# Three waits of a two-block transformer kernel: the first norm's sum, the load of x, the SSM's constants

## The diff under test

There are three parts. First norm: VectorE adds the four quarters of the squares and then halves the result twice, down to one column of 256, and TensorE sums that one column instead of sixteen; ScalarE squares the last quarter in one instruction instead of four. VectorE's first split now stands between these adds and the variance, and each of the other two behind a low part instead of ahead of a scaling. out_a: VectorE's wait for the load of x moves from ahead of the first walk to the first residual addition. SSM constants: the operations that stood between sc and sc_out are cut into steps that the hooks of sc_out's first 18 slabs call, on VectorE one step for about each slab, on ScalarE the three later functions in the sixth slab.

```diff
         def norm(n):
             if n == 0:
-                for k in range(KC):
-                    if k % 4 == 0 or k > 12:
-                        pe.wait_ge(norm_sq, k // 4 + 1 if k < 12 else k - 8)
-                    op = sums(0, (sq0,), k, k == 0, k == KC - 1)
+                pe.wait_ge(S("sq_sum"), 1)
+                op = sums(0, (sq0,), 0, True, True)
...
             act.wait_ge(loads[f"x{q}"], 16)
-            if q < 3:
-                A(sq0[:, 4 * q:4 * q + 4, :], x[:, 4 * q:4 * q + 4, :], ACT.Square).then_inc(norm_sq, 1)
-            else:
-                for k in range(12, KC):
-                    A(sq0[:, k, :], x[:, k, :], ACT.Square).then_inc(norm_sq, 1)
+            A(sq0[:, 4 * q:4 * q + 4, :], x[:, 4 * q:4 * q + 4, :], ACT.Square).then_inc(norm_sq, 1 if q < 3 else 4)
...
         A(trg[:, 0, :], V("log_dt"), ACT.Exp).then_inc(S("s_act"), 1)
-        act.wait_ge(S("s_dve"), 1)
-        A(trg[:, 2, :], trg[:, 2, :], ACT.Exp).then_inc(S("s_act"), 1)
-        A(trg[:, 3, :], trg[:, 3, :], ACT.Sin).then_inc(S("s_act"), 1)
-        A(trg[:, 4, :], trg[:, 4, :], ACT.Sin).then_inc(S("s_act"), 1)
+
+        def recurrence(slot):
+            if slot == 11:
+                act.wait_ge(S("s_dve"), 1)
+                A(trg[:, 2, :], trg[:, 2, :], ACT.Exp).then_inc(S("s_act"), 1)
+                A(trg[:, 3, :], trg[:, 3, :], ACT.Sin).then_inc(S("s_act"), 1)
+                A(trg[:, 4, :], trg[:, 4, :], ACT.Sin).then_inc(S("s_act"), 1)
         for i in range(4):
-            walk(Q_SCOUT + 3 * i, 12, split)
+            walk(Q_SCOUT + 3 * i, 12, split, recurrence if i == 0 else None)
             squares(2, i)
...
             for s in range(3):
-                if between is not None:
-                    between(s)
                 scaled(n, w, s)
                 if s > 0:
                     low_of(n, s - 1)
+                    if between is not None:
+                        between(s)
             return hook
...
         ts(dnh[:, 0:1], V("dn_norm"), 0.5, None, ALU.mult).then_inc(setup, 1)
+        for q in range(1, 4):
+            dve.wait_ge(norm_sq, q + 1)
+            link(tt(sq0[:, 0:4, :], sq0[:, 0:4, :], sq0[:, 4 * q:4 * q + 4, :], ALU.add))
+        link(tt(sq0[:, 0:2, :], sq0[:, 0:2, :], sq0[:, 2:4, :], ALU.add))
+        tt(sq0[:, 0, :], sq0[:, 0, :], sq0[:, 1, :], ALU.add).then_inc(S("sq_sum"), 1)
+        split(0, 0, POOL_NONE)
         variance(0)
...
         for gi in range(4):
-            if gi == 0:
-                dve.wait_ge(loads["xback"], 16)
 
             def out(half):
+                if gi == 0 and half == 0:
+                    dve.wait_ge(loads["xback"], 16)
                 into_x(G_OUTA + gi, Q_OUTA + 2 * gi + 2, gi, half, xacc, xacc)
...
-        dve.wait_ge(S("s_act"), 1)
-        link(tt(R[2], R[0], are, ALU.mult))
-        link(tt(R[1], R[0], aim, ALU.mult))
...
-        restart()
-        mods(0, 32)
-        link(stt(norm_g[:, :], mod[:, 16:32], 1.0, V("mix"), ALU.add, ALU.mult))
-        link(tt(norm_g[:, :], norm_g[:, :], V("final1"), ALU.mult))
+
+        def recurrence(step):
+
+            if step == 1:
+                dve.wait_ge(S("s_act"), 1)
+                link(tt(R[2], R[0], are, ALU.mult))
+                link(tt(R[1], R[0], aim, ALU.mult))
...
+            elif step == 7:
+                link(ts(R[3], R[1], 3.1415925, -3.1415925, ALU.min, ALU.max))
+                ts(R[4], R[3], 0.5, None, ALU.mult).then_inc(S("s_dve"), 1)
+            elif step == 17:
+                dve.wait_ge(S("s_act"), 4)
+                nc.vector.tensor_copy(mag[:, :], R[2])
+                ts(freq[:, :], R[1], 1 / two_pi, None, ALU.mult)
...
+            elif step == 33:
+                mods(0, 32)
+            elif step == 35:
+                link(stt(norm_g[:, :], mod[:, 16:32], 1.0, V("mix"), ALU.add, ALU.mult))
+                link(tt(norm_g[:, :], norm_g[:, :], V("final1"), ALU.mult))
+
         for i in range(4):
             restart()
             tiles_at = beside(T_SCOUT + 6 * i, ADA_SCOUT)
...
             def hook(slot):
                 tiles_at(slot)
+                recurrence(24 * i + slot)
                 if i >= 2 and slot == 7:
                     accumulate(2, i)
             walk(Q_SCOUT + 3 * i, 12, split, hook, pool=POOL_NONE, tail=out)
```

More of the change, by code:

```diff
@@ L1936, in _ @@
-        link(stt(norm_g[:, :], mod[:, 16:32], 1.0, V("mix"), ALU.add, ALU.mult))
-        link(tt(norm_g[:, :], norm_g[:, :], V("final1"), ALU.mult))
+        def recurrence(step):
[3 more added lines that the diff above has]
+                link(tt(R[1], R[0], aim, ALU.mult))
+            elif step == 3:
+                link(ts(R[5], R[1], 1 / two_pi, MAGIC, ALU.mult, ALU.add))
+                link(ts(R[5], R[5], -MAGIC, None, ALU.add))
+            elif step == 5:
+                for cw in (c1, c2, c3):
+                    link(stt(R[1], R[5], -cw, R[1], ALU.mult, ALU.add))
+            elif step == 7:
[5 more added lines that the diff above has]
+                ts(freq[:, :], R[1], 1 / two_pi, None, ALU.mult)
+                link(tt(R[5], R[4], R[4], ALU.mult))
+                link(ts(R[6], R[5], -2.0, 1.0, ALU.mult, ALU.add))
+            elif step == 19:
+                link(tt(R[5], R[5], R[2], ALU.mult))
+                link(ts(R[7], R[2], -1.0, None, ALU.add))
+                link(stt(R[5], R[5], -2.0, R[7], ALU.mult, ALU.add))
+            elif step == 21:
+                link(tt(R[7], R[2], R[3], ALU.mult))
+                link(tt(R[0], are, are, ALU.mult))
+                link(tt(R[1], aim, aim, ALU.mult))
+            elif step == 25:
+                link(tt(R[0], R[0], R[1], ALU.add))
+                link(nc.vector.reciprocal(R[0], R[0]))
+            elif step == 27:
+                link(tt(R[1], R[5], are, ALU.mult))
+                link(tt(R[2], R[7], aim, ALU.mult))
+                link(tt(R[1], R[1], R[2], ALU.add))
+            elif step == 29:
+                link(tt(R[1], R[1], R[0], ALU.mult))
+                link(tt(R[2], R[7], are, ALU.mult))
+                link(tt(R[5], R[5], aim, ALU.mult))
+            elif step == 31:
+                link(tt(R[2], R[2], R[5], ALU.subtract))
+                link(tt(R[2], R[2], R[0], ALU.mult))
+            elif step == 33:
[3 more added lines that the diff above has]
+                link(tt(norm_g[:, :], norm_g[:, :], V("final1"), ALU.mult))
```

## The computation

```python
def first_block(x, norm_w, ...):
    h = x
    for layer in range(DEPTH):
        hn = rmsnorm(h, norm_w[layer])
        if layer % 2 == 0:
            h = h + hybrid_layer(hn, ...)        # ends with concatenate([y_a, y_b]) @ w_out
        else:
            h = h + shortconv_layer(hn, ...)     # ends with (y * silu(z)) @ w_out
    return rmsnorm(h, final_norm_w)

def s5_branch(u, a_re, a_im, log_dt, b_re, b_im, ...):
    dt = jnp.exp(log_dt.astype(f32))[:, None]
    mag = jnp.exp(dt * a_re)
    abar_re = mag * jnp.cos(dt * a_im)
    abar_im = mag * jnp.sin(dt * a_im)
    den = a_re * a_re + a_im * a_im
    p_re = abar_re - 1.0
    f_re = (p_re * a_re + abar_im * a_im) / den
    f_im = (abar_im * a_re - p_re * a_im) / den
    ...

def second_block(x, c, ...):
    ...
    mod = c_act @ w_ada[l] + b_ada[l]
    ...
```

## The kernel as it stood

| what | us |
|---|---|
| median of 3 runs | 3213.08 (3209.61 to 3220.91) |
| the profiled execution's own time | 3211.97 |
| its span in the trace | 3210.2 |
| TensorE matmuls busy | 3039.9 (95% of the span) |
| VectorE busy | 2139.4 (67%) |
| ScalarE busy | 1503.2 (47%) |
| GpSimd busy | 430.2 (13%) |

### Profiler output for the unedited kernel

The page is one execution under the profiler, slowest core; times in us unless marked ns, Lnnn a source line. Parts: engine busy times, 40 slices in busy tenths (PEclk is TensorE's granted clock), DMA queues, the critical chain, the costliest instruction groups (busy, mean ns, idle before and its releaser), DMA issues.

```text
span 3210.2 us, 51647 instructions
## 1 busy us (share of the span) xinstructions
PE 3039.9 (95%) x17606; PEld 2598.6 (81%) x17606; DVE 2139.4 (67%) x3016; ACT 1503.2 (47%) x2167; POOL 430.2 (13%) x187
## 2 busy tenths in 40 slices
PE   7999999998999999999898999998998999999998
PEld 7888888887877888888786767677787788888887
DVE  5666666665568888888777777775678654334345
ACT  3444444444334444444444666664544444444443
POOL 0111011111000000000000000000002444444443
PEclk9999999999999999999998999998999999999999
DMA  5443434434457788778674444455776775555554
GB/s 192 144 131 127 135 128 133 136 132 137 134 195 253 291 303 297 277 280 326 240 245 160 146 150 146 156 175 166 241 272 219 254 261 186 180 187 181 187 177 164
DMA packets 172690, 629.41 MB, mean 196 GB/s; under 512 B 19224, under 2 KB 20376, under 8 KB 171808
## 3 DMA queue, kind: packets, MB, share of 16 engines
q1 hardware_dynamic: 164736, 601.45, 54.8%
q10 hardware_dynamic: 7840, 26.45, 2.4%
HBM read 615.22 MB, written 12.60 MB: 196 GB/s over the span
## 4 chain that ended last, share of the span: by engine, by line
PE 61%; issue 27%; DVE 6%; ACT 3%; DMA 2%; DVEq 0%; SPq 0%; POOL 0%; ACTq 0%; POOLq 0%
PE gemm L521 36%; PE gemm L523 18%; ACT wh L950 2%; DVE wl L1484 2%; PE side L653 1%; DMA raw<-in_stream 1%; PE side L660 1%; PE side L544 1%; PE side L665 1%; DVE ada_b L1801 0%; DVE cc L1489 0%; DMA xacc<-in_x 0%; DVE smx L1742 0%; ACT Sb L1097 0%; DMA vec<-in_vec 0%
## 5 line engine op out<-in xcount | busy, mean ns | idle before, releaser
L521 PE MATMUL gemm<-xs,wh 128*128 128x512 f32 x5120 | 1867.7, 406 | 73.7 <-DVE stage L1489 16.5
L1484 DVE TENSOR_TENSOR wl<-raw,wh 128x1024 fp32r<-128x1024 f32 x811 | 1037.4, 1283 | 798.2 <-ACT wh L950 776.8
L950 ACT ACTIVATE wh<-raw 128x1024 fp32r<-128x1024 f32 x939 | 987.6, 1058 | 1048.1 <-PE gemm L523 987.7
L523 PE MATMUL gemm<-xs,wl 128*128 128x256 f32 x5120 | 1439.8, 281 | 0.0
L521 PEld LDWEIGHTS gemm<-xs,wh 128*128 128x128 f32 x5120 | 967.6, 189 | 342.6 <-issue 69.8
L523 PEld LDWEIGHTS gemm<-xs,wl 128*128 128x128 f32 x5120 | 973.1, 190 | 1.5 <-issue 1.0
L521 PE MATMUL gemm<-hid,wh 128*128 128x512 f32 x2368 | 857.0, 404 | 40.8 <-DVE wl L1484 10.2
L523 PE MATMUL gemm<-hid,wl 128*128 128x256 f32 x2368 | 668.9, 282 | 0.0
L521 PEld LDWEIGHTS gemm<-hid,wh 128*128 128x128 f32 x2368 | 449.5, 190 | 160.2 <-issue 36.4
L523 PEld LDWEIGHTS gemm<-hid,wl 128*128 128x128 f32 x2368 | 449.2, 190 | 0.1
L1413 POOL TENSOR_TENSOR wl<-raw,wh 128x1024 fp32r<-128x1024 f32 x128 | 334.7, 2619 | 417.4 <-ACT wh L950 411.9
(11 more groups left out here) (373 smaller groups left out, 1964.5 us busy)
## 6 DMA issues: line engine op xcount, KB each, us to landing
raw<-in_stream SPq DMA_DIRECT2D x940, 512.0 KB, 3.7
ada_a<-in_ada SPq DMA_DIRECT2D x144, 512.0 KB, 4.9
ada_b<-in_ada SPq DMA_DIRECT2D x48, 512.0 KB, 5.1
stash<-stage ACTq DMA_DIRECT2D x12, 512.0 KB, 2.9
att<-stash ACTq DMA_DIRECT2D x8, 384.0 KB, 4.1
stash<-stA ACTq DMA_DIRECT2D x6, 512.0 KB, 5.1
x<-in_x SPq DMA_DIRECT2D x4, 512.0 KB, 7.1
xacc<-in_x ACTq DMA_DIRECT2D x1, 2048.0 KB, 8.7
```

What stands on the lines that cost most here:

```text
L521: mm(G[n][:, :], wh[:, slot, at:at + P], xk, start=first, stop=False, skip_group_check=True)
L523: op = mm(G[n][:, T:2 * T], wl[:, slot, at:at + P], xk[:, 0:T], start=False, stop=last, skip_group_check=True)
L950: A(wh[:, slot, :], raw[:, slot, :], ACT.Copy).then_inc(hi_ready, 1)
L1484: tt(wl[:, slot, :], raw[:, slot, :], wh[:, slot, :].bitcast(F32), ALU.subtract).then_inc(lo_ready[slot], 1)
```

## Measured

Change in run time: -0.86%.

| | before | after |
|---|---|---|
| median of four runs (lowest to highest), us | 3213.18 (3209.61 to 3220.91) | 3184.7 (3183.9 to 3191.12) |
| ratio after to before | | 0.9914 (0.99 to 0.9927) |
| the profiled execution's own time, us | 3211.97 | 3185.38 |

The account below looks back on a forecast made before the run. With TensorE busy for 95% of the span, only its standstills counted: 6.9 + 7.5 + 10.8 = 25.2 us, from 3213 to 3188 us, range 3182 to 3199.

Parts of the forecast that it names:

- First norm: At the start: VectorE's adds replace most matmul sums, column ready near 14.0 us, sums end near 15.0; 6.9 us less.
- Wait for x: At out_a's start: TensorE's 6.2 us wait goes and it restarts warm, worth 1.8 us; 7.5 of 8.0 us counted.
- SSM constants: Before sc_out: TensorE's 10.2 us wait goes, plus 1.6 for half clock, 1 us taken off; 10.8 us less.
- the one 5 us window that I priced: At out_a, 790 to 795 us: 3.6 us of TensorE's work ran at clock 0.50, worth 1.8 us.
- The feared loss of lead: In sc_out: VectorE's work per slab fits under TensorE's 2.8 us, but with no lead at first; 1 us taken off.
- the strongest way to no gain: In sc_out: 18 slabs each wait 0.7 us, eight at half clock cost 2.3 us extra; 31 us together, near 3219.

## Review

### Why the prediction was right

It forecast 25.2 us less, from 3213 to 3188; measured were 3184.7 us, 28.5 less by the medians and 26.6 by the two traces. The main cause is that TensorE, which sets the time with 95% busy, stood still at three places behind a slow sum and behind VectorE's program order, and no longer does: its first matmul with a slab starts 8.65 us earlier, and its waits of 6.2 us at out_a's start and of 10.2 us at sc_out's are gone. Each part alone took its own time away: 0.29% for the first norm, 0.26% for the wait for x, 0.39% for the SSM's constants, 0.94% together, against 0.86% (0.73 to 1.0) for the whole change. So within the noise they are separate and add up.

- **First norm, forecast 6.9 us, found 7.4** (the start up to the copy of the gate sums, 75.8 to 68.4 us). The argument was that 64 one-column matmul records, which kept TensorE from 8.24 to 22.05 us, are replaced by VectorE's adds behind the last square. The adds ended near 14.2 and the four remaining records at 15.3 us, forecast 14.0 and 15.0, so the sum came 6.7 us earlier, a little less than forecast. Two things the prediction had not counted came on top: GpSimd's power behind the variance took 0.71 us instead of 1.54 (why is not shown), so that TensorE's transposes of it start 7.6 us earlier, and the splits stand in other places. TensorE's first matmul with a slab came 8.65 us earlier (28.27 to 19.62), but the copy of the gate sums only 7.4: in both traces the chain through the first slabs then goes from VectorE's scaling to ScalarE's high part and back, and the first matmul's extra lead was not kept. The Trainium skill, "VectorE: DVE Perf Modes", section "Why `tensor_reduce` can't reduce along partition axis", says that VectorE's lanes have no path from one to another. No run here tries that: VectorE only folds the 16 columns of each partition into one, and the sum over partitions stays four matmul records of 0.98 us in all.
- **Wait for x, forecast 7.5 us, found 8.9.** This is the term that was sized too small. VectorE stood 7.9 us for a 2 MB load which it needed only eight slabs later; with it stood the variance that releases TensorE, 6.2 us. I added 1.8 us for the restart at half clock, 8.0 together, and then counted only 7.5, with no row behind the half microsecond taken off; it was not due, since with its wait moved nobody waited for the load. And the half clock cost more than the one 5 us window that I priced: in the next one (795 to 800 us) the granted clock was still 0.89. In the stretch from the load's issue to the use of the condition vector TensorE's standing fell by 6.35 us (9.76 to 3.41) and its busy time by 2.55 (138.14 to 135.59). With the wait moved alone the stretch fell from 147.9 to 138.9 us.
- **SSM constants, forecast 10.8 us, found 10.3 with all parts and 11.7 with this part alone** (the stretch from sc's last tanh to the load of the relative bias, 158.9, 148.6 and 147.2 us). The wait of 10.2 us is gone in both. The feared loss of lead did not come: TensorE had no wait for a slab's low part in sc_out, and VectorE, behind at first, was waiting 2.0 us for ScalarE's high part at the ninth slab. So the strongest way to no gain, 0.7 us for each of 18 slabs and a cold clock, did not happen, and the 1 us that I took off for the missing lead was not due. That 10.3 lies so near 10.8 is partly luck. Cut at the first of the 32 one-column records that sum squares near sc_out's end, the stretch shows the full gain of 11.75 us in its first part, and a loss of 1.45 us in its last, where the granted clock was 0.80 before and 0.71 after (each line gives a stretch, its length, the busy time of TensorE, its weight loads, VectorE, ScalarE and GpSimd, then the granted clock and the DMA; first two lines before, last two after):

```profile
1529.90:1675.80 145.90, 133.47 (x743) 115.07 (x742) 106.87 (x159) 59.61 (x69) 0.00 (x0) 0.96 0.70 248
1675.80:1688.80 13.00, 12.12 (x82) 11.31 (x80) 4.64 (x12) 4.10 (x9) 0.33 (x1) 0.80 0.29 86
1515.90:1650.05 134.15, 131.63 (x743) 113.71 (x742) 105.78 (x159) 59.62 (x69) 0.00 (x0) 1.00 0.75 269
1650.05:1664.50 14.45, 13.57 (x82) 12.62 (x80) 4.64 (x12) 4.10 (x9) 0.33 (x1) 0.71 0.25 77
```

  With this part alone the two pieces took 133.9 and 13.3 us, so the lower clock in the last piece, and not a smaller gain at the wait, makes up most of the difference between 10.3 and 11.7. With the same operations in one block behind one split, TensorE stood 9.35 us and the time was 9 us above that of the spread steps. The amount of small work is the same; what counts is that no block outlasts the slabs in stock. The block was not small work alone: of the 10.3 us between its first operation and its end before the change, VectorE waited 2.0 for ScalarE's exponent and sines (and its operations number 33, where the prediction says 34).
- **The clock.** Before the change the granted clock was 0.50, its level of 1.2 GHz, in the windows after both stops (790 to 795 and 1545 to 1550 us), and again after the stop of 9.35 us that the block behind one split brought; with the stops gone it is 1.00 in the windows at both places. The Trainium skill, "TensorE: Matmul & The Clock Gate", section "Part 1: The HAM clock gate (the "warmup" mystery)", calls the slow level the default that activity releases; the traces agree, in that the clock rose to 1.00 while matmuls went on behind each stop. A stop therefore costs more than its length: taking away the stop of 10.2 us shortened the stretch up to the one-column records by 11.75 us with all parts and by 12.0 with this part alone, and 1.8 us of the 11.75 are busy time that the half clock had cost (133.47 against 131.63).

What stays open: from the use of the condition vector to sc's end the trace of before took 602.1 us and the five others 604.1 to 605.3. The part behind sc_out took 1521.4 us before, 1518.4 to 1519.5 with all parts or one of them, and 1527.0 with the constants in one block. Neither goes with a part of the change. Each kernel has one trace, so whether this is scatter between executions was not settled. The times of one kernel scatter by themselves, and the scatter goes with the mean granted clock: of the kernel before's 13 runs beside the experiments, those at 0.986 took 3210 to 3213 us, those at 0.984 3215 to 3220. Why the clock differs from run to run is not shown.

### What to carry to other kernels

When the bounding engine is fed through a ring a few slabs deep, look in the other engines' programs for any wait or block longer than that stock, and move the wait to the first use, or cut the block into pieces between the splits. Moving the block one split later is not enough: in one block it cost 9 us here, spread over 18 slabs nothing. And price a standstill at its length plus the restart at half clock: here 10.2 us of standing cost about 12.

### What the runs showed of the hardware

In the first norm a one-column float32 matmul record took 0.216 us, as long as its weight load (64 loads in 13.73 us, 64 matmuls in 13.81). That looks like the price at the slow clock: the matmuls of 512 columns that follow took 0.63 us, as they do at a granted clock of 0.50 later (0.40 at 1.00), although the clock column reads 1.00 in these first microseconds and so can't be taken at its word there. Near sc_out's end, at 1.00, 32 such records took 3.49 us, 0.109 each (1675.80 to 1679.29 before the change), and weight loads filled that time too. A sum over many such columns is thus a string of weight loads, and VectorE folded fifteen of the sixteen columns away in five adds of 5.0 us together, the first two of them while the last quarter was still arriving and being squared.

The granted clock fell to 0.50 not only in standstills. After the change it did so at 1652.7 us, in the course of those 32 one-column records, with TensorE's records leaving no gap since 1650.05; before the change it fell within a microsecond of their end.
